# Modulation tiles ahead of raw weights in a diffusion backbone's opening, and a norm's mean inside the FFN's first product group

## What was changed

In the opening's queue the first modulation tile of each group is loaded ahead of the pair's first raw weight tile and the second ahead of its second one; the others stay behind. On DVE the rotary steps of the fourth and sixth group come after that group's third modulation tile and no longer ahead of its first. In both trunks the mean of the norm's second block is taken between the two halves (24 products each) of the FFN's first product group, not ahead of it; the argument `beside` now carries the norm, the block and the bank.

```diff
--- before.py
+++ after.py
@@ -1242,7 +1242,7 @@
                         mm = product(pe, ps[:, 2 * t, 0:CW], wi_hi[:, t, 0, kk], wi_lo[:, t, 0, kk],
                                      hh[:, kk, cs[c]], hl[:, kk, cs[c]], kk == 0, kk == KT - 1)
                     if beside is not None:
-                        tail.mean(pe, beside, end_bank[beside])
+                        beside[0].mean(pe, beside[1], beside[2])
                     for kk in range(KT):
                         mm = product(pe, ps[:, 2 * t + 1, 0:CW], wi_hi[:, t, 1, kk], wi_lo[:, t, 1, kk],
                                      hh[:, kk, cs[c]], hl[:, kk, cs[c]], kk == 0, kk == KT - 1)
@@ -1291,11 +1291,10 @@
                 tile(LAST, 2)
                 tile(LAST + 1, 2)
                 pe.wait_ge(taken, place[LAST + 1, 0] + 1)
-                norm.mean(pe, 1, mean_bank[1])
                 pe.wait_ge(win_low, 1)
                 pe.wait_ge(norm.logged, 1)
                 pe.wait_ge(taken, place[LAST, 1] + 1)
-                hidden(0, 0, 0, first=True)
+                hidden(0, 0, 0, first=True, beside=(norm, 1, mean_bank[1]))
                 pe.wait_ge(taken, place[LAST + 1, 2] + 1)
                 norm.mean(pe, 2, mean_bank[2])
                 pe.wait_ge(win_low, 2)
@@ -1315,7 +1314,7 @@
                         if c == 0:
                             pe.wait_ge(win_low, 2 * L + t + 1)
                         pe.wait_ge(hid_done, 6 * L + 2 * c + t - 1)
-                        hidden(L, c, t, beside=0 if (c, t) == (2, 0) else None)
+                        hidden(L, c, t, beside=(tail, 0, end_bank[0]) if (c, t) == (2, 0) else None)
                     if c < 2:
                         contract(L - 1 if c == 0 else L, (c - 1) % NC)
                 pe.wait_ge(tail.logged, 1)
@@ -1947,8 +1946,12 @@
 
                 mods.load_row(sp)
                 for p in range(PAIRS):
+                    first, second, *others = mod_tiles(p)
+                    mods.load(sp, first)
                     if p + 1 < PAIRS:
                         weights(2 * p + 2)
+                    mods.load(sp, second)
+                    if p + 1 < PAIRS:
                         weights(2 * p + 3)
                     if p == 2:
                         sp.wait_ge(rows_done, GROUPS)
@@ -1959,7 +1962,7 @@
                         turn_head(0)
                     elif p == 5:
                         turn_head(1)
-                    for n in mod_tiles(p):
+                    for n in others:
                         mods.load(sp, n)
                 sp.wait_ge(ck_in, 16)
 
@@ -2211,10 +2214,10 @@
                 dve.tensor_reduce(lamw[:, 0:2], lamp[:, 0:3:2], AX_X, ALU.add).then_inc(lam_step, 1)
                 dve.tensor_scalar(subg[:], subg[:], 1.0 - LAM_INIT, None, ALU.mult)
                 for p in range(PAIRS):
-                    if p in (3, 5):
-                        rope((p - 3) // 2)
                     for n in mod_tiles(p):
                         mods.multiply(dve, n)
+                        if p in (3, 5) and n == mod_tiles(p)[2]:
+                            rope((p - 3) // 2)
                     if p == 0:
                         dve.wait_ge(lam_exp, 1)
                         dve.tensor_tensor(lamw[:, 4:5], lamw[:, 3:4], lamw[:, 2:3], ALU.subtract).then_inc(lam_step, 1)
```

## The computation

```python
def adaln(cvec, w, b):
    mod = jax.nn.silu(cvec) @ w + b
    return jnp.split(mod, 6, axis=-1)

for l in range(DEPTH):
    m_ctx = adaln(c_ctx, w_mod[l], b_mod[l])
    m_lat = [m[:, None, :] for m in adaln(c, w_mod[l], b_mod[l])]
    hp = modulate(rmsnorm(xp, norm1_g[l]), m_ctx[0], m_ctx[1])
    hs = modulate(rmsnorm(xs, norm1_g[l]), m_lat[0], m_lat[1])
    ...
    hp = modulate(rmsnorm(xp, norm2_g[l]), m_ctx[3], m_ctx[4])
    hs = modulate(rmsnorm(xs, norm2_g[l]), m_lat[3], m_lat[4])
    xp = xp + m_ctx[5] * swiglu(hp, w_ffn_in[l], w_ffn_out[l])
    xs = xs + m_lat[5] * swiglu(hs, w_ffn_in[l], w_ffn_out[l])
```

## The kernel as it stood

| | us |
|---|---|
| time, median of 3 runs | 2911.45 (2910.43 to 2916.18) |
| the profiled execution's own time | 2910.82 |
| its span | 2908.7 |
| PE busy | 2763.7 (95%) |
| DVE busy | 1308.6 (45%) |
| ACT busy | 815.0 (28%) |
| POOL busy | 760.6 (26%) |

### Profiler output for the unedited kernel

One profiled execution on the slowest core, in us unless ns is written; L12 is line 12 of the kernel. 1 busy time (PEld: TensorE's weight loads), 2 busy tenths in 40 slices (PEclk: granted clock), 3 DMA queues, 4 the chain that ended last, 5 costly groups with the idle time before them and its releaser, 6 DMA issues. The chain is left out here.

```text
span 2908.7 us, 40372 instructions
## 1 busy us (share of the span) xinstructions
PE 2763.7 (95%) x16566; PEld 2641.1 (91%) x16566; DVE 1308.6 (45%) x2132; ACT 815.0 (28%) x1273; POOL 760.6 (26%) x334
## 2 busy tenths in 40 slices
PE   6997888999999999999999997899999999999997
PEld 5997677999999999999899996559999999999997
DVE  6698886743222222222557513555432222222224
ACT  5113665251111111111542232542511111111113
POOL 1572123521111111111322222334311111111112
PEclk9998999999999999999999998999999999999999
DMA  6443101411111111100325434324111111111001
GB/s 246 163 152 102 21 17 62 178 59 44 43 43 43 43 43 43 43 32 30 110 104 201 148 114 166 127 80 151 58 44 43 43 43 43 43 43 43 32 11 65
DMA packets 57724, 227.13 MB, mean 78 GB/s; under 512 B 7376, under 2 KB 17296, under 8 KB 47120
## 3 DMA queue, kind: packets, MB, share of 16 engines
q1 hardware_dynamic: 56032, 225.12, 21.9%
q10 hardware_dynamic: 1584, 0.51, 0.1%
HBM read 191.52 MB, written 29.88 MB: 76 GB/s over the span
## 5 line engine op out<-in xcount | busy, mean ns | idle before, releaser
L219 PE MATMUL ps<-hh,wi_hi 128*128 128x384 f32 x2112 | 709.6, 336 | 0.0
L220 PE MATMUL ps<-hl,wi_hi 128*128 128x384 f32 x2112 | 707.1, 335 | 0.0
L221 PE MATMUL ps<-hh,wi_lo 128*128 128x384 f32 x2112 | 707.1, 335 | 0.0
L1345 DVE TENSOR_TENSOR hid<-ps,hid 128x384 f32<-128x384 f32 x132 | 73.6, 557 | 993.9 <-ACT hid L1047 993.9
L219 PEld LDWEIGHTS ps<-hh,wi_hi 128*128 128x128 f32 x2112 | 398.0, 188 | 1.1 <-issue 0.6
L220 PEld LDWEIGHTS ps<-hl,wi_hi 128*128 128x128 f32 x2112 | 397.9, 188 | 1.1 <-issue 0.6
L221 PEld LDWEIGHTS ps<-hh,wi_lo 128*128 128x128 f32 x2112 | 397.7, 188 | 0.0
L1047 ACT ACTIVATE hid<-ps 128x384 f32<-128x384 f32 x132 | 65.0, 492 | 1132.0 <-PE ps L221 1132.0
L1176 POOL TENSOR_TENSOR wi_lo<-raw_in,wi_hi 128x2048 fp32r<-128x2048 f32 x44 | 203.0, 4614 | 654.2 <-ACT wi_hi L1037 654.1
L1356 DVE SCALAR_TENSOR_TENSOR x<-ps,mod,x 128x128 f32<-128x128 f32 (+1 forms) x704 | 326.9, 512 | 77.0 <-PE ps L221 72.8
L219 PE MATMUL ps<-hid_hi,wo_hi 128*128 128x384 f32 x1056 | 354.0, 335 | 2.8 <-DVE x L1356 2.7
(11 more groups left out here) (296 smaller groups left out, 4571.5 us busy)
## 6 DMA issues: line engine op xcount, KB each, us to landing
raw_in<-in_w_ffn_in_dram SPq DMA_DIRECT2D x44, 1024.0 KB, 4.8
wmt<-in_w_mod_t_dram SPq DMA_DIRECT2D x56, 512.0 KB, 3.5
raw_out<-in_w_ffn_out_dram SPq DMA_DIRECT2D x22, 1024.0 KB, 4.8
gla_spill<-turn SPq DMA_DIRECT2D x24, 576.0 KB, 3.0
oraw<-in_w_in_odd_dram SPq DMA_DIRECT2D x24, 512.0 KB, 4.4
wmt_odd<-in_w_mod_t_dram SPq DMA_DIRECT2D x24, 512.0 KB, 4.4
x<-in_x_dram SPq DMA_DIRECT2D x8, 1152.0 KB, 9.8
wm<-in_w_mod_dram SPq DMA_DIRECT2D x16, 512.0 KB, 10.7
```

Source lines behind the costliest of these rows:

```text
L219: pe.matmul(acc, w_hi, in_hi, start=first, stop=False)
L220: pe.matmul(acc, w_hi, in_lo, start=False, stop=False)
L221: return pe.matmul(acc, w_lo, in_hi, start=False, stop=last)
L1345: dve.tensor_tensor(hid[:, t], ps[:, 2 * t + 1, 0:CW], hid[:, t], ALU.mult).then_inc(hid_done, 1)
```

## A guess before measuring

The opening was to become bound by TensorE's own end, the mid norms by the unmoved chain of ScalarE and VectorE. About 5 us plus 7 us (3.5 per layer) is 12: 2911.45 - 12 = 2899.5 us, range 2895.0 to 2905.0.

## On the chip

Change in run time: -0.3%.

| | before, us | changed, us |
|---|---|---|
| median of 6 runs each | 2912.25 (2910.43 to 2916.18) | 2902.71 (2901.26 to 2911.65) |
| ratio, 95% interval | | 0.997 (0.996 to 0.9981) |
| the profiled execution's span | 2908.7 | 2909.6 |
| PE busy | 2763.7 | 2765.8 |
| DVE busy | 1308.6 | 1317.0 |

By the ratio the change takes off some 8.7 us, between 5.5 and 11.6, or 0.3% of the kernel; by the medians it is 9.5 us. The profiled execution of the changed kernel was the slowest of its six (2911.65 us): in the fourth stage, gated linear attention, it ran about 10 us more at the half clock than a second trace of the same kernel, and that stage took 172.8 us instead of 167.8.

What follows compares the result with a forecast made beforehand.

Steps and rivals of the forecast that it cites:

- 5 from the opening: End of the opening: tiles fill VectorE's waits, about 7 us less on VectorE, TensorE's end becomes the limit; about 5 us.
- 3.5 from each mid norm: Both mid norms: 24 products fill the second mean's wait; lead about 6.5 us, of which about 3.5 stay per layer.
- TensorE's own end, 245.67 us: End of the opening: with VectorE ending near 244.5, TensorE's end and a last eviction behind it become the limit.
- the clock at the start of the next stage: Start of the stage after the opening: the clock there may add a little to the 12 us; no size given.
- the chain that makes them: Mid norms: ScalarE and VectorE's chain does not move; its gate product at 2092.57 to 2093.13 releases the fifth product group.
- The way to the other side: Opening: raw weights queue behind two more tiles; if late in several pairs, TensorE starves, about 2918 us; slower 0.03.

## Review

### Why the direction was right and the sizes were not

The forecast was 12 us less (2899.5 us): 5 from the opening, 3.5 from each mid norm. Measured were some 8.7 us less by the ratio of 0.997 (0.996 to 0.9981), with medians of 2902.71 against 2912.25.

**The main cause.** Two stretches of idle TensorE time were filled: the end of the opening, where TensorE waited for VectorE (6.79 us, now 1.53), and the second mean of the norm in trunk 0 (4.0 us of waiting and 6.8 us at the half clock, 1.2 of 2.4 GHz, now neither). The opening became 3.8 us shorter where no half clock came into it and 2.1 where it did, about 3.0 as the mean of four traces; the norm of trunk 0 3.6; that of trunk 1 0.5. Together about 7.1 us, within the interval of 5.5 to 11.6; what the whole kernel gained beyond them is put down to no stretch here. With the mean's move alone the kernel took 2909.73 us against 2911.99, and with the opening's part alone 2907.82, so both parts carry it.

**The opening: mechanism right, size off (5 forecast, about 3.0 measured).** The forecast let VectorE finish 7 us earlier and took TensorE's own end, 245.67 us, as fixed. Both failed. In the trace of the changed kernel without a half clock, VectorE's waits on tiles and the turned head fell by 5.7 us, from 25.8 to 20.1, and it ended 4.0 us earlier, counted from ScalarE's eviction ahead of the ninth weight tile (106.38 us behind it, 110.37 before), together with ScalarE's last eviction. And TensorE's end moved: at the ninth weight tile it waited 0.34 us for GpSimd's low part before, and 1.7 to 1.9 us in four traces with the opening's edit. The wait alone brings 5.26 us of saved idle time down to 3.8, and 3.4 us at the half clock behind it, in two of the four, take another 1.7. GpSimd is late because VectorE's multiplies now fall beside its pooling steps, which take 19.5 to 19.7 us instead of 17.7. Where only the rotary steps were put back, VectorE stood idle beside these steps, and they took 17.4 us with no wait at that tile. So the filled time was not free: it slowed another engine that TensorE waits for. The Trainium skill, "SBUF — State Buffer", section "Who interferes with whom", says that a VectorE instruction with two inputs in SBUF contends with a GpSimd instruction that reads SBUF, as its second input comes through a read interface that the two share, and calls this an exclusive lock. The trace agrees: such a multiply takes 1.23 us alone and up to 3.97 beside GpSimd. In one place a multiply began at 123.17 us and took its 1.23, a GpSimd copy begun at 123.31 lasted until 125.31, the next multiply, begun at 124.50, took 1.88, and GpSimd's sum begun beside that one 3.01 instead of 2.16.

To put one of GpSimd's steps off into the next pair moved the wait from the ninth tile to the eleventh, where it was 2.96 us (2907.44 us for the kernel). GpSimd was then idle for 12.6 us where the step had been, and late behind its new place, so a whole step was too much to move; a part of one was not tried.

That the clock at the start of the next stage might add a little did not come true: its first matmuls took 1.17 us instead of 2.15, but the product behind them waited 2.89 us for VectorE instead of 1.91 and so began 4.06 us into the stage, as before (4.05).

**Trunk 0's norm: right (3.5 forecast, 3.6 measured).** The products that need only the first block filled the wait for the sum, the half clock did not come, and the third mean came 7.0 us sooner. About half of it was given back at the gate products, as forecast: TensorE waited three times for one (2.6 us in all). The forecast took the chain that makes them as fixed, and here it was: the one that releases the fifth product group ended 51.2 us behind the norm's first mean in both kernels.

**Trunk 1's norm: the chain behind it was taken as fixed, and it moved (3.5 forecast, 0.5 measured).** The lead at the third mean was much the same, 6.8 us. But the gate product that releases the fifth product group ended 52.3 and 52.4 us behind the norm's first mean in the changed kernel's two traces, where it was 51.0 before. It is VectorE's, behind a ScalarE eviction, which stands behind ScalarE's cast of the output weights, which waits for their load. That load could be cast 6.0 to 6.2 us after its issue in all five traces with the mean moved and the cast in place, and after 4.7 to 4.8 in the two others. So TensorE waits 1.9 to 2.1 us at the fifth product group, where it waits 0.6 to 0.8 in trunk 0, and 3.4 us at the half clock follow in four of those five traces. The forecast's 3.5 less 1.3 for the late load and 1.7 for the half clock is 0.5. With the cast moved one step later, the wait and the half clock were gone and the norm gained 4.4 us instead of 0.5; that kernel took 2902.99 us against 2913.53. What holds the load up may be a 16 KB packet of instructions of about 1 us, which falls inside it in those five traces, and in that of the kernel with the cast moved, and behind it in the two others; this coincidence was not tested by itself. The Trainium skill, "Runtime: NRT & Kernel Launch", section "Instruction fetch mechanics", says that instructions are refilled in 16 KiB blocks by DMA, at a cost that is mostly hidden. The packets are here as it says; the cost, if the 1.3 us are theirs, was not hidden, as the load is on the chain that TensorE waits for.

**The way to the other side** was that raw weights stand behind tiles that VectorE has not used yet, and TensorE starves. The changed kernel has no such wait. With the rotary steps put back it shows once, 2.57 us at 221.82 us; what lengthened the opening there (by 3.3 us) was mostly that VectorE waited 15.7 and 8.0 us for the turned heads and ended late. So the queue's order is worth something only together with the move of the rotary steps.

**Left open.** Why 3.4 us at the half clock follow some waits of 1.7 to 2.1 us and not others. Attention took 3.4 and 3.5 us longer in the changed kernel's traces than in that of before, but also 3.3 where only the mean was moved, which leaves opening and attention as they were. In the eight traces, all with the same code for it, it took from 244.0 us (the kernel before) to 247.9. So this is not put down to the change, and its cause stays open.

### What to carry to other kernels

When an engine's waits are filled, ask who shared its memory while it stood idle, and whether the matrix engine waits for that other engine; here 5.3 us of saved idle time became 3.8 in this way. A lead that is won at one point is kept only as far as the slowest chain behind it allows: follow that chain to its DMA load, and put work that waits for a load (here one cast) behind the step that the chain needs from the same engine. Two layers with the same code need not gain the same: read each stage in its own trace.

### What was not expected of the hardware

Waits of TensorE of only 1.7 to 2.1 us were followed by 3.4 us at the half clock in six of nine cases, at a cost of about 1.7 us each. A GpSimd sum over 128x1183 went from 2.16 to 3.01 us when a VectorE multiply ran beside it. And a 1,024 KB load landed after 6.0 to 6.2 us in the six traces in which a 16 KB packet of instructions fell into it, and after 4.7 in the two in which none did.
